# Compression's first layer: which operand is the weights and which one moves

## The diff under test

The operands of the first layer change places. Keys and values, two groups and 31 blocks become 128 weight columns (124 and four zeros), and a 128 x 256 piece of w1 moves. One matmul holds the blocks of keys and of values; a tile of w1 has four such pieces, so 12 matmuls per tile. Key tiles accumulate in bank 6, value tiles in bank 7, and only the matching 64 rows of each are read. The gelu's result has blocks on partitions (`hid_rows`), so two transposes into bank 6 and a VectorE copy bring the hidden channels onto partitions. They come after the key heads; four query heads are then turned before the second layer, and the other four after it. Block splitting becomes one operation on ScalarE and one on VectorE where there were two each.

```diff
-        blk = late.take("blk", [P, 2, LP, GROUPS, N_CMP])
+        blk = late.take("blk", [P, LP, 2, DH])
...
+        hid_rows = sb("hid_rows", [P, CMP_HID])
+        hid = sb("hid", [P, HT, 2, DH])
...
 # ScalarE
                 if j == 6:
-                    for c in range(2):
-                        act.wait_ge(blk_ok, GROUPS * (c + 1))
-                        act.activation(b_hi[:, c].rearrange("p l g n -> p (l g n)"),
-                                       blk[:, c].rearrange("p l g n -> p (l g n)"), ACT.Copy).then_inc(bhi_ok, 1)
+                    act.wait_ge(blk_ok, 2 * GROUPS + 1)
+                    act.activation(b_hi[:, :, :, :], blk[:, :, :, :], ACT.Copy).then_inc(bhi_ok, 1)
...
                 act.wait_ge(tile_mm, H0 + 4 * (c + 1))
-                act.activation(hid[:, c, :, :], psum[:, 6 + c, 0:HT * GROUPS * N_CMP].rearrange(
-                    "p (h n) -> p h n", h=HT), ACT.Gelu).then_inc(hid_ok, 1)
+                act.activation(hid_rows[c * DH:(c + 1) * DH, :], psum[c * DH:(c + 1) * DH, 6 + c, 0:CMP_HID],
+                               ACT.Gelu).then_inc(hid_ok, 1)
...
 # VectorE
                 dve.wait_ge(pair_ok, 128)
+                dve.memset(blk[:, :, :, GROUPS * N_CMP:DH], 0.0).then_inc(blk_ok, 1)
...
                 if j == 6:
-                    for c in range(2):
-                        dve.wait_ge(bhi_ok, c + 1)
-                        dve.tensor_tensor(b_lo[:, c].rearrange("p l g n -> p (l g n)"),
-                                          blk[:, c].rearrange("p l g n -> p (l g n)"),
-                                          b_hi[:, c].rearrange("p l g n -> p (l g n)").bitcast(F32), ALU.subtract
-                                          ).then_inc(blo_ok, 1)
+                    dve.wait_ge(bhi_ok, 1)
+                    dve.tensor_tensor(b_lo[:, :, :, :], blk[:, :, :, :], b_hi[:, :, :, :].bitcast(F32), ALU.subtract
+                                      ).then_inc(blo_ok, 1)
...
-            dve.wait_ge(cmp_mm, 1)
-            dve.tensor_copy(m.kcT[0:DH, :], psum[0:DH, 6, 0:N_CMP]).then_inc(cmp_ok, 1)
-            dve.tensor_copy(m.kcT[DH:P, :], psum[DH:P, 6, 0:N_CMP]).then_inc(cmp_ok, 1)
-            dve.wait_ge(cmp_mm, 2)
-            dve.tensor_copy(m.vc[:, :], psum[0:N_CMP, 7, 0:GROUPS * DH]).then_inc(cmp_ok, 1)
+            dve.wait_ge(hidT_mm, 1)
+            dve.tensor_copy(hid[:, :, :, :].rearrange("p h c n -> p (h c n)"), psum[:, 6, 0:HT * P]).then_inc(hidT_ok, 1)
             for u in range(HEADS + 1, 2 * HEADS, 2):
+                if u == HEADS + 5:
+                    dve.wait_ge(cmp_mm, 1)
+                    dve.tensor_copy(m.kcT[0:DH, :], psum[0:DH, 7, 0:N_CMP]).then_inc(cmp_ok, 1)
+                    dve.tensor_copy(m.kcT[DH:P, :], psum[DH:P, 7, 0:N_CMP]).then_inc(cmp_ok, 1)
+                    dve.wait_ge(cmp_mm, 2)
+                    dve.tensor_copy(m.vc[:, :], psum[0:N_CMP, 6, 0:GROUPS * DH]).then_inc(cmp_ok, 1)
...
 # TensorE, in round t
                     pe.wait_ge(wlo_ok, i + 1)
-                    pe.wait_ge(blo_ok, c + 1)
-                    for n in range(KD):
-                        l = half * KD + n
-                        for o, (w, x) in enumerate(((w_hi, b_hi), (w_hi, b_lo), (w_lo, b_hi))):
-                            mm = pe.matmul(psum[:, 6 + c, h * GROUPS * N_CMP:(h + 1) * GROUPS * N_CMP],
-                                           w[:, i % 2, n * P:(n + 1) * P], x[:, c, l, :, :].rearrange("p g n -> p (g n)"),
+                    pe.wait_ge(blo_ok, 1)
+                    for n in range(4):
+                        l = 8 * (t % 2) + 4 * half + n
+                        for o, (x, w) in enumerate(((b_hi, w_hi), (b_lo, w_hi), (b_hi, w_lo))):
+                            mm = pe.matmul(psum[:, 6 + c, 0:CMP_HID], x[:, l].rearrange("p c n -> p (c n)"),
+                                           w[:, i % 2, n * CMP_HID:(n + 1) * CMP_HID],
                                            start=(l == 0 and o == 0), stop=(l == LP - 1 and o == 2))
...
 # TensorE, after the rounds
             for u in range(HEADS):
                 turn(u)
+            pe.wait_ge(hid_ok, 2)
+            for h in range(HT):
+                mm = pe.transpose(psum[:, 6, h * P:(h + 1) * P], hid_rows[:, h * P:(h + 1) * P], m.eye[:, :])
+            mm.then_inc(hidT_mm, 1)
+            pe.wait_ge(q_rot, 2 * QT)
+            for u in range(HEADS, HEADS + 4):
+                turn(u)
             pe.wait_ge(w2_in, 16)
-            pe.wait_ge(hid_ok, 2)
+            pe.wait_ge(hidT_ok, 1)
...
-            pe.wait_ge(q_rot, 2 * QT)
-            for u in range(HEADS, 2 * HEADS):
+            for u in range(HEADS + 4, 2 * HEADS):
                 turn(u)
...
 # layout of w1 in memory, made before the launch
     def hidden_tiles(w):
-        t = column_tiles(w).reshape(HT, P, 2, LP // 2, P).transpose(0, 2, 1, 3, 4)
-        return t.reshape(2 * HT, P, LP // 2, P)
+        return w.reshape(LP // 4, 4, P, CMP_HID).transpose(0, 2, 1, 3)
```

More of the change, by code:

```diff
@@ L139, in project @@
         pairs = m.mla_values().take("pairs", [P, 2, GROUPS, S])
-        b_hi = sb("b_hi", [P, 2, LP, GROUPS, N_CMP], F32R)
-        b_lo = sb("b_lo", [P, 2, LP, GROUPS, N_CMP], F32R)
+        b_hi = sb("b_hi", [P, LP, 2, DH], F32R)
+        b_lo = sb("b_lo", [P, LP, 2, DH], F32R)
         w2 = sb("w2", [P, 2, HT, DH])
-        hid = sb("hid", [P, 2, HT, GROUPS * N_CMP])
+        hid_rows = sb("hid_rows", [P, CMP_HID])
+        hid = sb("hid", [P, HT, 2, DH])
         posT = sb("posT", [P, LP])
@@ L160, in project @@
         krot = sb("krot", [P, QT, ROPE])
-        spare = sb("spare", [P, 256])
         x_in = [sem(f"x_in{t}") for t in range(QT)]
@@ L175, in project @@
             sem("lat_sq"), sem("lat_var"), sem("lat_std"), sem("lat_rs"), sem("lat_ok"), sem("latT_mm"), sem("latT_ok"))
+        hidT_mm, hidT_ok = sem("hidT_mm"), sem("hidT_ok")
         b_mm, b_row = sem("b_mm"), sem("b_row")
@@ L306, in _ @@
                             act.wait_ge(rows_a, t + 1)
-                            act.activation(spare[:, 0:hi - lo], m.rows[:, t, lo:hi], ACT.Square,
+                            act.activation(hid_rows[:, 0:hi - lo], m.rows[:, t, lo:hi], ACT.Square,
                                            accum_out=stat[:, 4, t:t + 1] if c == 0 else m.lsum[:, t:t + 1]
@@ L329, in _ @@
                 act.activation(m.latT[:, c, :], psum[:, c, :], ACT.Copy, scale=qkvg[:, c:c + 1]).then_inc(latT_ok, 1)
-            act.wait_ge(blo_ok, 2)
+            act.wait_ge(blo_ok, 1)
             act.wait_ge(b_out, 16)
@@ L456, in blocks @@
                                       ap=[raw.ap[0], [2, LP], [CMP_STRIDE, N_CMP]])
-                        dve.tensor_tensor(blk[:, c, :, g, :], raw, posT[:, :].unsqueeze(2).to_broadcast([P, LP, N_CMP]),
+                        dve.tensor_tensor(blk[:, :, c, g * N_CMP:(g + 1) * N_CMP], raw, posT[:, :].unsqueeze(2).to_broadcast([P, LP, N_CMP]),
                                           ALU.add).then_inc(blk_ok, 1)
@@ L600, in _ @@
                     i = H0 + 2 * t + half
-                    c, h = t // 2, t % 2
+                    c = t // 2
                     pe.wait_ge(wlo_ok, i + 1)
-                    pe.wait_ge(blo_ok, c + 1)
-                    for n in range(KD):
-                        l = half * KD + n
-                        for o, (w, x) in enumerate(((w_hi, b_hi), (w_hi, b_lo), (w_lo, b_hi))):
-                            mm = pe.matmul(psum[:, 6 + c, h * GROUPS * N_CMP:(h + 1) * GROUPS * N_CMP],
-                                           w[:, i % 2, n * P:(n + 1) * P], x[:, c, l, :, :].rearrange("p g n -> p (g n)"),
+                    pe.wait_ge(blo_ok, 1)
[4 more added lines that the diff above has]
+                                           w[:, i % 2, n * CMP_HID:(n + 1) * CMP_HID],
                                            start=(l == 0 and o == 0), stop=(l == LP - 1 and o == 2))
@@ L625, in _ @@
                 turn(u)
+            pe.wait_ge(hid_ok, 2)
[5 more added lines that the diff above has]
+                turn(u)
             pe.wait_ge(w2_in, 16)
-            pe.wait_ge(hid_ok, 2)
+            pe.wait_ge(hidT_ok, 1)
             for g in range(GROUPS):
                 for h in range(HT):
-                    mm = pe.matmul(psum[g * DH:(g + 1) * DH, 6, 0:N_CMP], w2[:, 0, h, :],
-                                   hid[:, 0, h, g * N_CMP:(g + 1) * N_CMP], start=(h == 0), stop=(h == HT - 1))
+                    mm = pe.matmul(psum[g * DH:(g + 1) * DH, 7, 0:N_CMP], w2[:, 0, h, :],
+                                   hid[:, h, 0, g * N_CMP:(g + 1) * N_CMP], start=(h == 0), stop=(h == HT - 1))
             mm.then_inc(cmp_mm, 1)
@@ L634, in _ @@
                 for h in range(HT):
-                    mm = pe.matmul(psum[0:N_CMP, 7, g * DH:(g + 1) * DH], hid[:, 1, h, g * N_CMP:(g + 1) * N_CMP],
+                    mm = pe.matmul(psum[0:N_CMP, 6, g * DH:(g + 1) * DH], hid[:, h, 1, g * N_CMP:(g + 1) * N_CMP],
```

(3 more changed lines are left out.)

## The computation

```python
cmp_start = jnp.arange(n_cmp) * CMP_STRIDE                  # n_cmp = 31, stride 16
cidx = cmp_start[:, None] + jnp.arange(CMP_LEN)[None, :]    # blocks of 32 tokens

def compress(raw, w1, w2):                                  # w1: 2048 x 256, w2: 256 x 64
    blk = raw[:, cidx] + cmp_pos[None, None, :, None, :]
    blk = jnp.moveaxis(blk, 3, 2).reshape(B, n_cmp, G, CMP_LEN * dh)
    return jax.nn.gelu(blk @ w1, approximate=False) @ w2

k_cmp = compress(kc, cmp_k_w1, cmp_k_w2)
v_cmp = compress(vc, cmp_v_w1, cmp_v_w2)
```

## The kernel as it stood

| | |
|---|---|
| median of 3 runs | 1833.64 us (1833.19 to 1835.01) |
| the profiled execution | 1826.97 us, span 1824.9 us, mean granted TensorE clock 0.962 |
| TensorE busy | 1694.7 us, 93% of the span, 8905 matmuls |
| VectorE, ScalarE, GpSimd busy | 1345.1, 629.9, 323.2 us |

### Its profile

How to read it: one execution, slowest core, us unless ns; L and a number is a source line. 1 busy time by engine, 2 the same in 40 slices (tenths; PEclk the granted TensorE clock), 3 DMA queues, 4 the chain that set the end, 5 groups by cost and what they waited for, 6 DMA issues and landing times. The chain is left out here.

```text
span 1824.9 us, 26553 instructions
## 1 busy us (share of the span) xinstructions
PE 1694.7 (93%) x8905; PEld 1347.1 (74%) x8905; DVE 1345.1 (74%) x3357; ACT 629.9 (35%) x998; POOL 323.2 (18%) x305
## 2 busy tenths in 40 slices
PE   7999899896989999999875999999999998999997
PEld 6877566676865566665474999898788887888885
DVE  3455676545779799779389888587788887888887
ACT  3433454522210122222032444456333333333333
POOL 0100020201001134443011322000322222222220
PEclk9987999898999999999888999999999999999999
DMA  6520000032216689887944897443999999999995
GB/s 229 204 93 24 1 2 1 14 129 81 92 46 212 206 265 313 286 301 240 351 149 147 269 300 253 146 128 118 338 322 322 323 320 325 306 322 319 324 321 203
DMA packets 215116, 380.76 MB, mean 209 GB/s; under 512 B 16707, under 2 KB 148099, under 8 KB 214892
## 3 DMA queue, kind: packets, MB, share of 16 engines
q1 hardware_dynamic: 159840, 226.40, 37.8%
q0 software_dynamic: 37952, 143.18, 22.7%
q10 hardware_dynamic: 17228, 9.98, 1.8%
HBM read 340.66 MB, written 41.98 MB: 210 GB/s over the span
## 5 line engine op out<-in xcount | busy, mean ns | idle before, releaser
L1811 PE MATMUL psum<-v_hi,wa_hi 128*128 128x512 f32 x768 | 301.2, 392 | 12.7 <-DVE wa_lo L1762 12.7
L1811 PE MATMUL psum<-v_lo,wa_hi 128*128 128x512 f32 x768 | 300.3, 391 | 0.0
L1811 PE MATMUL psum<-v_hi,wa_lo 128*128 128x512 f32 x768 | 300.3, 391 | 0.0
L1725 ACT ACTIVATE v_hi<-v_raw 128x1024 fp32r<-128x1024 f32 x126 | 133.7, 1061 | 312.8 <-PE psum L1811 231.1
L1394 POOL DMA_INDIRECT u_rows<-u,eid x128 | 157.2, 1228 | 421.7 <-DVE sdot L1516 386.1
L1705 POOL DMA_INDIRECT v_rows<-v,eid x128 | 131.1, 1024 | 540.6 <-DVE x_back L1773 377.7
L103 PE MATMUL psum<-h_hi,u_hi 128*128 128x384 f32 x512 | 180.2, 352 | 35.8 <-DVE u_lo L1522 35.8
L1599 PE MATMUL psum<-h_raw,u_raw 128*128 128x384 f32 x512 | 175.4, 500 | 15.4 <-ACT act_out L1410 8.2
L1811 PEld LDWEIGHTS psum<-v_hi,wa_hi 128*128 128x128 f32 x768 | 145.1, 189 | 44.9 <-DVE wa_lo L1762 10.0
L103 PE MATMUL psum<-h_lo,u_hi 128*128 128x384 f32 x512 | 175.1, 342 | 0.0
L103 PE MATMUL psum<-h_hi,u_lo 128*128 128x384 f32 x512 | 175.0, 342 | 0.0
(11 more groups left out here) (286 smaller groups left out, 2868.4 us busy)
## 6 DMA issues: line engine op xcount, KB each, us to landing
v_raw<-v SPq DMA_DIRECT2D x126, 512.0 KB, 5.2
u_raw<-uT SPq DMA_DIRECT2D x66, 512.0 KB, 4.7
v_first<-uT SPq DMA_DIRECT2D x62, 512.0 KB, 5.9
acts<-act_out SPq DMA_DIRECT2D x128, 192.0 KB, 3.4
acts_in<-acts SPq DMA_DIRECT2D x128, 192.0 KB, 4.2
wq_raw<-wq SPq DMA_DIRECT2D x16, 512.0 KB, 3.5
gates<-dense ACTq DMA_DIRECT2D x2, 4096.0 KB, 29.2
gates_in<-gates SPq DMA_DIRECT2D x128, 64.0 KB, 4.9
```

Of the source, the lines that this page charges most:

```text
L1725: act.activation(hi[:, c, :], raw[:, c, :], ACT.Copy).then_inc(vhi_ok, 1)
L1811: mm = pe.matmul(psum[:, 2 * t + b, :], w[:, c, ts], v[:, c, bs], start=(first and n == 0), stop=(last and n == 2), skip_group_check=True)
```

## Expected

TensorE was taken to set the pace, without idle stretches, from 107.34 to 154.41 us. 1833.64 - 14.0 (first layer) - 3.0 (clock) + 0.5 (added work) gave about 1817 us, 8 times in 10 between 1811 and 1825.

## On the chip

Faster: a run takes 1.2% less time than it did.

| | before | after |
|---|---|---|
| median | 1833.41 us | 1810.38 us |
| ratio | | 0.9877 (0.9844 to 0.9910) |
| profiled execution | 1826.97 us, span 1824.9 | 1809.03 us, span 1807.3 |
| TensorE busy, matmuls | 1694.7 us, 8905 | 1676.4 us, 8811 |
| mean granted clock | 0.962 | 0.965 |

The kernel is 23 us faster by the medians (before, the median is now of four executions); 1817 had been forecast, and at least 1811. Of the four executions of the kernel after, one took 9484.25 us; the ratio leaves it out, and the median of the other three is 1809.03 us. In a second comparison on one chip the ratio was 0.9887 (0.9856 to 0.9917), 20.4 us. The two profiled executions differ by 17.9 us.

The account below looks back on a forecast made before the run.

Parts of the forecast that it names:

- added transposes and copy: After compression's first layer: two transposes at 0.12 us, a hidden VectorE copy and block splitting, together given 0.5 us of added cost.
- First layer, forecast 14.0 saved: Compression's first layer: 192 matmuls taking 25.03 us become 96 at 0.115 us, 11.0 us, so 14.0 saved.
- The clock, forecast 3 saved: Projections between first-layer stretches: 6.2 us lost to a low clock; wide moves should keep it up, half counted, 3 us.
- strongest way to a slower kernel: First layer and projections both run at the lower clock level, 22.1 and 31.8 us, about 1841 us; slower given 0.03.
- copy of the transposed hidden channels: VectorE copy after the first layer, claimed to be hidden by the turning of four query heads.
- let what the stage saves reach the end: After the first-layer rounds: nothing later overlaps this stage, so what TensorE saves there should reach the kernel's end.

## Looking back

### Why the prediction was too cautious

**The direction and both savings were foreseen; the size of the clock's part was wrong.** The kernel became 23 us faster (1833.41 to 1810.38), with 16.5 forecast and 1811 as the lowest time. The main cause is that TensorE, which sets the pace from the first projection to the attention, needed 38.24 us there instead of 57.94, with half the number of matmuls in compression's first layer and a granted clock of 1.00 throughout. Of these 19.7 us, 11.9 lie in the first layer itself (25.03 to 13.09) and 8.1 in instructions that the change did not touch: the projections between the first layer's stretches (22.04 to 15.67) and the turning of the key heads (5.19 to 3.49), which, but for the first projection, had run at granted clocks of 0.59 to 0.74 and now run at 1.00. The added transposes and copy cost 0.3. By an estimate below, about half of the 19.7 is the clock and half the number of matmuls.

**First layer, forecast 14.0 saved, measured 11.9.** The 96 matmuls were priced at 0.115 us, said to be on the slope between matmuls of 384 and 512 columns (0.172 and 0.232 us); that line gives 0.112, and 0.115 is the price of 384 columns scaled down. Past the first they start about 0.119 us apart, so it was a good estimate all the same. What the sum left out is the start: in each of the four stretches the first matmul holds up the second by 0.4 us more than that. (4 x 0.4) + (96 x 0.119) is 13.0, the 13.09 measured. The old stretches have such a start too (0.3 us more than the pace), so pricing a stretch by its count alone takes away a cost that stays. Not all of the 11.9 is the number of matmuls: with half of the old matmuls left out, the four stretches took 12.00 us at clock 1.00. All of them at that clock would be an estimated 22.7 (twice 12.00, less four starts counted twice), so some 2.3 of the 11.9 are the clock as well, and the clock's whole part is about 10.4 of the 19.7 us.

**The clock, forecast 3 saved, measured 8.1 outside the first layer.** This is the step that failed. The prediction saw the 6.2 us that the slow projections cost, but counted half of them without a row that said half, and did not look at the instructions after the last stretch: the key heads lost another 1.7 us to the same cause. All of it came back: the windows of every stretch, every projection and the key heads show 1.00 after the change. The stage thus gained 3.2 us more than the 16.5 forecast: 5.1 by the clock and 0.2 by a smaller cost of the added work, less 2.1 by the first layer. By itself that would have put the kernel at about 1814 us (1833.64 less 19.7), inside the range of 1811 to 1825 that was forecast; that it came out just below is in part the scatter between executions.

**Is it the clock?** Yes, for what the unchanged instructions gained; this is shown by a kernel that removes nothing. With the old 192 matmuls, each moving its 62 columns four times, the stage took 49.22 us instead of 57.94: first-layer stretches of 6.08 us at clock 1.00, projections of 3.9 us, key heads 3.59. That kernel took 1822.24 us against 1830.31, ratio 0.9957 (0.9941 to 0.9974). From there to the changed kernel the stage loses 11.0 us more, by half the number of matmuls.

**Is width what keeps the clock?** Not alone. With the old 62 columns but half of the contraction left out (96 matmuls), the clock stayed at 1.00 too: stretches of 3.00 us, projections of 3.97 to 3.99, 1806.03 us in all. So either half of the change holds the clock up, and their gains can't be added: the wider columns alone gave 8.1 us, the halved number alone 24.3 (with half of the work missing), both together 20.4 beside them on one chip (the four stretches take 13.09 us with 96 wide matmuls and 12.00 with 96 narrow ones). Which of the two does it in the changed kernel is not a question that these runs separate.

**The clock fell without an idle gap.** TensorE was busy without a gap in the old stretch that was granted only 0.81 of full speed (6.96 us busy of 6.96). The same 192 matmuls with 248 columns moving were busy just as fully (6.08 of 6.08) and kept 1.00: at the same busy share the clock fell in the one kernel and held in the other. The Trainium skill, "TensorE: Matmul & The Clock Gate", section "HAM oscillation — how this bites in real kernels", puts the rule as avoiding idle gaps of TensorE; this trace shows a fall without any. The Trainium skill, same page, section "What's actually happening", says that the gate follows how busy the engine has been recently and knows two states, 1.2 and 2.4 GHz. With the two states the trace agrees: in the old stretches narrow matmuls start either 0.11 or 0.21 us apart. Why the narrow ones let the clock fall is not shown here.

**Why halving the number paid although each matmul moves four times the columns.** At clock 1.00 a 62-column matmul starts every 0.112 us and one of 256 columns every 0.119, so four times the columns cost 0.007 us more. The Trainium skill, same page, section "LDWEIGHTS (loading the stationary operand)", prices a load by its columns over 1.2, an estimate of 107 ns for 128; the pace of 0.112 is near it, at clock 1.00 (at the lower level it is 0.21, and a single load lasts 0.19 us in the trace, overlapping its neighbours). That would fit a pace set by the loading of weights as long as few columns move; no run here varied the weights, so this reason is not shown.

**What did not happen.** The forecast's strongest way to a slower kernel, in which the shorter stretches leave the clock low and it takes 1841 us, did not come: nothing in the stage ran below 1.00. The copy of the transposed hidden channels was indeed hidden behind the turning of four query heads. The last 3 us, between the stage's 19.7 and the 23.0 of the first comparison, are no further effect of the change that a trace shows: beside each other on one chip the kernels differ by 20.4 us, and two executions of the kernel before come 3 us apart in the last product, far behind this stage. The forecast let what the stage saves reach the end, and that held: at the first matmul of that product the changed kernel is ahead by 19.0 us in one pair of profiles (1276.6 and 1257.6) and by 20.4 in the other (1277.1 and 1256.7). A little was lost on the way, which the forecast had at nothing: from the attention's first matmul to its first MLA score the changed kernel took 64.8 and 65.4 us, the kernel before 63.7 and 63.8.

### What to carry to other kernels

Read the granted clock of the neighbours of a stretch of narrow matmuls, also behind its end: what it costs may stand on lines that the change doesn't touch (8.1 of 19.7 us here). Where weights are loaded for every matmul, try letting the operand with more columns move, so that fewer matmuls do the work: in this kernel 62 columns cost 0.112 us a matmul, 256 cost 0.119. To tell the clock from the work, repeat the moving columns for nothing: if the kernel gets faster and the granted clock rises, as here, the clock was a cost.

### What the runs showed that was not expected

- Adding work made a kernel faster: 192 matmuls moving 248 columns instead of 62 took 8.1 us off the whole (1822.24 against 1830.31).
- Stretches of 62-column matmuls of 3.0 us between projections kept the clock at 1.00 in all four rounds; stretches of 5.8 to 7.0 us had it fall within them (0.81 to 0.98) and left it low for the projections behind (0.59 to 0.74).
- Three executions of the kernel that moves the 62 columns four times had the attention's first part at 65.0, 65.3 and 70.4 us, the longest with 20 us at a granted clock of 0.50, while the first-layer rounds ahead of it were the same within 0.05 us. What sets the length of that stretch is open.
